# Attention by pairs of heads: both heads' rotary scores in half of the rows each

**Profiler page.** One profiled execution on the slowest core, in us unless ns is written; L12 is line 12 of the kernel. 1 busy time (PEld: TensorE's weight loads), 2 busy tenths in 40 slices (PEclk: granted clock), 3 DMA queues, 4 the chain that ended last, 5 costly groups with the idle time before them and its releaser, 6 DMA issues.

```text
span 3456.6 us, 47210 instructions
## 1 busy us (share of the span) xinstructions
PE 3179.6 (92%) x20134; PEld 2659.4 (77%) x20134; DVE 1462.8 (42%) x2137; ACT 1062.3 (31%) x1433; POOL 185.5 (5%) x285
## 2 busy tenths in 40 slices
PE   5699899989899997879999899999999999999988
PEld 2488788866677986767988677886877998986777
DVE  3499852344434221192243454323334332244443
ACT  1333333222324212123232343323333323322322
POOL 1033330000000000000000000000000000000000
PEclk7899999999999998899999999999999999999999
DMA  9899985511364687785652555565443443421132
GB/s 357 312 334 353 316 295 210 199 57 37 110 214 165 219 219 196 271 321 216 219 192 79 178 200 190 183 215 195 163 167 118 132 125 121 136 88 37 37 124 96
DMA packets 288096, 639.18 MB, mean 185 GB/s; under 512 B 21280, under 2 KB 54192, under 8 KB 277264
## 3 DMA queue, kind: packets, MB, share of 16 engines
q1 hardware_dynamic: 262896, 524.58, 44.0%
q0 software_dynamic: 24992, 111.59, 9.4%
HBM read 561.01 MB, written 75.04 MB: 184 GB/s over the span
## 4 chain that ended last, share of the span: by engine, by line
PE 67%; DVE 8%; DMA 7%; PEld 7%; issue 4%; ACT 3%; PEldq 2%; DVEq 1%; ACTq 0%; POOL 0%; SPq 0%; POOLq 0%
PE bank L302 35%; PE bank L306 21%; PE bank L331 4%; DMA raw<-in_ada_w 3%; PEld bank L770 2%; DMA raw<-in_s_w_in 2%; PEld bank L764 2%; DVE arena L1996 1%; DVE w_lo L406 1%; DMA raw<-in_mla_w_in 1%; DVE arena L2425 1%; DMA s_in_dram<-arena 1%; PEld bank L820 1%; PE bank L609 1%; ACT hT_hi L456 1%
## 5 line engine op out<-in xcount | busy, mean ns | idle before, releaser
L406 DVE TENSOR_TENSOR w_lo<-raw,w_hi 128x2048 fp32r<-128x2048 f32 (+3 forms) x364 | 619.0, 1717 | 1216.3 <-ACTq L400 1212.5
L302 PE MATMUL bank<-hT_hi,w_hi 128*128 128x384 f32 (+1 forms) x2608 | 904.1, 347 | 56.9 <-DVEq L407 35.7
L399 ACT ACTIVATE w_hi<-raw 128x2048 fp32r<-128x2048 f32 (+3 forms) x364 | 521.5, 1452 | 1300.8 <-PE bank L302 670.6
L302 PE MATMUL bank<-hT_lo,w_hi 128*128 128x384 f32 (+1 forms) x2608 | 887.4, 340 | 0.0
L302 PE MATMUL bank<-hT_hi,w_lo 128*128 128x384 f32 (+1 forms) x2608 | 886.8, 340 | 0.0
L302 PEld LDWEIGHTS bank<-hT_hi,w_hi 128*128 128x128 f32 (+1 forms) x2608 | 493.7, 189 | 129.1 <-issue 82.2
L302 PEld LDWEIGHTS bank<-hT_lo,w_hi 128*128 128x128 f32 (+1 forms) x2608 | 493.9, 189 | 1.5
L302 PEld LDWEIGHTS bank<-hT_hi,w_lo 128*128 128x128 f32 (+1 forms) x2608 | 493.2, 189 | 1.4
L306 PE MATMUL bank<-w_hi,hT_hi 128*128 128x512 f32 x1056 | 424.7, 402 | 12.5 <-DVE hT_lo L460 12.2
L306 PE MATMUL bank<-w_lo,hT_hi 128*128 128x512 f32 x1056 | 419.5, 397 | 0.0
L306 PE MATMUL bank<-w_hi,hT_lo 128*128 128x512 f32 x1056 | 419.4, 397 | 0.0
(11 more groups left out here) (324 smaller groups left out, 2739.8 us busy)
## 6 DMA issues: line engine op xcount, KB each, us to landing
raw<-in_ada_w SPq DMA_DIRECT2D x192, 1024.0 KB, 5.3
raw<-in_mla_w_in SPq DMA_DIRECT2D x64, 768.0 KB, 7.4
raw<-in_gla_w_in SPq DMA_DIRECT2D x48, 1024.0 KB, 7.5
raw<-in_mla_w_in SPq DMA_DIRECT2D x40, 1024.0 KB, 7.0
raw<-in_mla_w_out SPq DMA_DIRECT2D x32, 1024.0 KB, 5.3
raw<-in_s_w_in SPq DMA_DIRECT2D x32, 1024.0 KB, 7.5
s_out_dram<-arena POOLq DMA_DIRECT2D x32, 512.0 KB, 5.8
s_in_dram<-arena POOLq DMA_DIRECT2D x16, 1024.0 KB, 9.1
```

The lines of the kernel that those rows point to most:

```text
L302: mm = nc.tensor.matmul(banks[m][0:width, 0:TOK], wp[:, slot, k, at:at + width], hp[:, kt, :], start=(first and n == 0), stop=(last and n ...
L399: nc.scalar.activation(dst, src_, ACT.Copy)
L406: nc.vector.tensor_tensor(dst, src_, pick(w_hi, *part)[0], ALU.subtract)
```

**Old kernel.**

- median of 3 runs: 3464.74 us
- the profiled execution's own time: 3458.35 us
- its span: 3456.6 us
- mean granted TensorE clock: 0.966
- TensorE matmul (PE) busy: 3179.6 us, 92%
- TensorE weight load (PEld) busy: 2659.4 us, 77%
- VectorE (DVE) busy: 1462.8 us, 42%
- ScalarE (ACT) busy: 1062.3 us, 31%
- chain that ended last, by engine: PE 67%, DVE 8%, DMA 7%, PEld 7%, issue 4%

**Reference program.**

```python
def mla_keys_values(ckv, krope, w_ukv):
    kv = (ckv @ w_ukv).reshape(b, t, MLA_HEADS, QK_NOPE + V_HEAD)     # 16 heads, 128 + 128
    k_nope, v = jnp.split(kv, [QK_NOPE], axis=-1)
    k_rope = jnp.broadcast_to(krope[:, :, None, :], (b, t, MLA_HEADS, QK_ROPE))   # 64, one for all heads
    return jnp.concatenate([k_nope, k_rope], axis=-1), v
...
    sc = jnp.einsum('bqhd,bkhd->bhqk', qi, k).astype(jnp.float32) * scale
    p = jax.nn.softmax(sc, axis=-1).astype(v.dtype)
    return jnp.einsum('bhqk,bkhd->bqhd', p, v)
...
    return (o.reshape(b, t, MLA_WIDTH) * jax.nn.silu(gate)) @ w_out
```

**Modification.** TensorE's, ScalarE's and VectorE's attention programs go by pairs. Scores of both heads are computed in one group with one drain; in each query tile the two plain products come first and then the two rotary products, each over 64 rows, from a key tile that is copied whole (no zeros). Maxima and sums have a place for each head of the pair. ScalarE now copies pieces 1 and 3, VectorE pieces 0 and 2, and the order of the work within a pair is new.

```diff
@@ -491,7 +491,7 @@
         rope_tmp = view(tmp0 + 6272, 2, LAT)
 
         kT = view(tmp0, 2, 2, KEYS)
-        kr_pad = view(tmp0 + 2048, 2, KEYS)
+        kr_both = view(tmp0 + 2048, KEYS)
         ckvT = view(tmp0 + 2048, 4, KEYS)
         v_sb = scratch[:, 10240:12288].rearrange("p (b t v) -> p b t v", b=2, t=4)
         o_sb = view(0, NT, D)
@@ -520,8 +520,8 @@
         glu_ready = sem("glu_ready")
         x_added = sem("x_added")
         rs = small[:, 3:6]
-        mx = small[:, 8:16]
-        sm = small[:, 16:24]
+        mx = [small[:, 8 + 3 * hh:11 + 3 * hh] for hh in range(2)]
+        sm = [small[:, 16 + 3 * hh:19 + 3 * hh] for hh in range(2)]
         eps_c = small[:, 63:64]
         ada_pick = small[:, 48:50]
 
@@ -737,7 +737,7 @@
         def copy_piece(eng, l, pair, j):
 
             unit, copy = {"act": (nc.scalar, act_copy), "dve": (nc.vector, nc.vector.tensor_copy)}[eng]
-            if j % 2 != (eng == "dve"):
+            if j % 2 != (eng == "act"):
                 return
             unit.wait_ge(kv_ready, 32 * nth(l) + 4 * pair + j + 1)
             if j < 2:
@@ -775,41 +775,35 @@
                         mm.then_inc(chunk_used, 1)
                 nc.tensor.drain().then_inc(kv_ready, 1)
 
-            def scores(h):
-
-                pe.wait_ge(kv_copied, 2 * base + 4 * (h // 2) + 2)
-                if h >= 2:
-                    pe.wait_ge(exps_ready, base + h - 1)
+            def scores(pair):
+
+                pe.wait_ge(kv_copied, 2 * base + 4 * pair + 2)
+                if pair:
+                    pe.wait_ge(exps_ready, base + 2 * pair)
                 for t in range(3):
                     a, b = seen(t)
-                    out = score_bank(h, t)
-                    nc.tensor.matmul(out, qn[:, h, t * P:(t + 1) * P], kT[:, (h // 2) % 2, h % 2, a:b],
-                                     start=True, stop=False)
-                    nc.tensor.matmul(out, qr[:, h // 2, t * P:(t + 1) * P], kr_pad[:, h % 2, a:b],
-                                     start=False, stop=True)
+                    at = slice(t * P, (t + 1) * P)
+                    for hh in range(2):
+                        nc.tensor.matmul(score_bank(hh, t), qn[:, 2 * pair + hh, at], kT[:, pair % 2, hh, a:b],
+                                         start=True, stop=False, skip_group_check=True)
+                    for hh in range(2):
+                        rows = slice(hh * ROPE, (hh + 1) * ROPE)
+                        nc.tensor.matmul(score_bank(hh, t), qr[rows, pair, at], kr_both[rows, a:b],
+                                         start=False, stop=True, skip_group_check=True)
                 nc.tensor.drain().then_inc(scores_ready, 1)
 
-            pe.wait_ge(ckv_lo_ready, 4 * nth(l) + 4)
-            for j in range(4):
-                piece(0, j)
-            scores(0)
-            for h in range(HEADS):
-                n, pair, hh = base + h, h // 2, h % 2
-                if h + 1 < HEADS:
-                    scores(h + 1)
-                if pair + 1 < 8:
-                    piece(pair + 1, 2 * hh)
-                pe.wait_ge(probs_ready, n + 1)
-
-                p = p_sb[:, hh]
+            def turn_probs(h):
+                pe.wait_ge(probs_ready, base + h + 1)
+                p = p_sb[:, h % 2]
                 for kk in range(3):
                     for t in (1, 2):
                         at = (kk % 2) * LAT + (t - 1) * P
                         nc.tensor.transpose(banks[4 + kk // 2][:, at:at + P], p[:, t, kk * P:(kk + 1) * P], ident[:, :])
                 nc.tensor.transpose(banks[5][:, LAT:LAT + P], p[:, 0, 0:P], ident[:, :])
                 nc.tensor.drain().then_inc(probsT_ready, 1)
-                if pair + 1 < 8:
-                    piece(pair + 1, 2 * hh + 1)
+
+            def weighted_sum(h):
+                n, pair, hh = base + h, h // 2, h % 2
                 pe.wait_ge(probsT_copied, 2 * (n + 1))
                 pe.wait_ge(kv_copied, 2 * base + 4 * pair + 4)
                 if h:
@@ -820,6 +814,28 @@
                     nc.tensor.matmul(banks[6][:, CTX:TOK], v_[:, 1 + kk, :], pT[:, 1 + kk, :],
                                      start=(kk == 0), stop=(kk == 2))
                 nc.tensor.drain().then_inc(heads_ready, 1)
+
+            pe.wait_ge(ckv_lo_ready, 4 * nth(l) + 4)
+            for j in range(4):
+                piece(0, j)
+            scores(0)
+            for pair in range(8):
+                more = pair + 1 < 8
+                if more:
+                    piece(pair + 1, 0)
+                if pair:
+                    weighted_sum(2 * pair - 1)
+                if more:
+                    piece(pair + 1, 1)
+                turn_probs(2 * pair)
+                if more:
+                    piece(pair + 1, 2)
+                weighted_sum(2 * pair)
+                turn_probs(2 * pair + 1)
+                if more:
+                    piece(pair + 1, 3)
+                    scores(pair + 1)
+            weighted_sum(HEADS - 1)
 
 
 
@@ -940,23 +956,28 @@
                 for t in range(3):
                     a, b = seen(t)
                     nc.scalar.activation(p_sb[:, h % 2, t, 0:b - a], score_bank(h, t), ACT.Exp, scale=SM_SCALE,
-                                         bias=mx[:, t:t + 1], accum_out=sm[:, t:t + 1])
+                                         bias=mx[h % 2][:, t:t + 1], accum_out=sm[h % 2][:, t:t + 1])
                 nc.scalar.drain().then_inc(exps_ready, 1)
 
-            for j in (0, 2):
-                copy_piece("act", l, 0, j)
-            split_pair("act", l, 1)
-            exps(0)
-            for h in range(HEADS):
-                if h + 1 < HEADS:
-                    exps(h + 1)
-                if h // 2 + 1 < 8:
-                    copy_piece("act", l, h // 2 + 1, 2 * (h % 2))
+            def probsT_copy(h):
                 act.wait_ge(probsT_ready, base + h + 1)
                 act_copy(pT[:, 1:3, :], banks[4][:, :].rearrange("p (a b) -> p a b", a=2))
                 nc.scalar.drain().then_inc(probsT_copied, 1)
-                if h % 2 and h < 14:
-                    split_pair("act", l, (h + 3) // 2)
+
+            for j in (1, 3):
+                copy_piece("act", l, 0, j)
+            split_pair("act", l, 1)
+            for pair in range(8):
+                exps(2 * pair)
+                exps(2 * pair + 1)
+                if pair + 1 < 8:
+                    copy_piece("act", l, pair + 1, 1)
+                probsT_copy(2 * pair)
+                if pair + 1 < 8:
+                    split_pair("act", l, pair + 2)
+                probsT_copy(2 * pair + 1)
+                if pair + 1 < 8:
+                    copy_piece("act", l, pair + 1, 3)
             act.wait_ge(heads_done, base + HEADS)
             split_h("act")
 
@@ -1086,31 +1107,27 @@
                 dve.wait_ge(ckv_hi_ready, 4 * nth(l) + kt + 1)
                 nc.vector.tensor_tensor(ckv_lo[:, kt, :], ckvT[:, kt, :], ckv_hi[:, kt, :], ALU.subtract).then_inc(ckv_lo_ready, 1)
             nc.vector.drain()
-            nc.vector.memset(kr_pad, 0.0)
-            nc.vector.drain()
-            for hh in range(2):
-                rows = slice(hh * ROPE, (hh + 1) * ROPE)
-                nc.vector.tensor_copy(kr_pad[rows, hh, :], krT[rows, :])
+            nc.vector.tensor_copy(kr_both, krT)
 
             dve.wait_ge(stored, 32 * (nth(l) + 1))
             base = 16 * nth(l)
 
             def maxes(h):
-                dve.wait_ge(scores_ready, base + h + 1)
+                dve.wait_ge(scores_ready, 8 * nth(l) + h // 2 + 1)
                 for t in range(3):
-                    nc.vector.reduce_max(mx[:, 4 + t:5 + t], score_bank(h, t), AX.X)
+                    nc.vector.reduce_max(mx[h % 2][:, t:t + 1], score_bank(h, t), AX.X)
                 nc.vector.drain()
-                nc.vector.tensor_scalar(mx[:, 0:3], mx[:, 4:7], -SM_SCALE, None, ALU.mult)
+                nc.vector.tensor_scalar(mx[h % 2], mx[h % 2], -SM_SCALE, None, ALU.mult)
                 nc.vector.drain().then_inc(maxes_ready, 1)
 
             def normalize(h):
                 dve.wait_ge(exps_ready, base + h + 1)
-                nc.vector.reciprocal(sm[:, 4:7], sm[:, 0:3])
+                nc.vector.reciprocal(sm[h % 2], sm[h % 2])
                 nc.vector.drain()
                 for t in range(3):
                     a, b = seen(t)
                     p = p_sb[:, h % 2, t, 0:b - a]
-                    nc.vector.tensor_scalar(p, p, sm[:, 4 + t:5 + t], None, ALU.mult)
+                    nc.vector.tensor_scalar(p, p, sm[h % 2][:, t:t + 1], None, ALU.mult)
                 nc.vector.drain().then_inc(probs_ready, 1)
 
             def gate_head(h):
@@ -1118,26 +1135,30 @@
                 nc.vector.tensor_tensor(h32[:, h, :], banks[6][:, 0:TOK], gateT[:, h, :], ALU.mult)
                 nc.vector.drain().then_inc(heads_done, 1)
 
-            for j in (1, 3):
-                copy_piece("dve", l, 0, j)
-            split_pair("dve", l, 1)
```

(33 more changed lines are left out.)

**Effect.** The edit hardly moved the run time (-0.25%).

The changed kernel takes 3455.18 us (median of 17 runs) against 3465.03 us for the kernel before in the same rounds: ratio 0.9975, 95% interval 0.9963 to 0.9986. It is 9.85 us faster, about half of the 20 us that were forecast, inside the stated range. The profiled execution took 3449.31 us, with a span of 3447.5 us, 9.1 less than before.

The account below looks back on a forecast made before the run. TensorE's own list of products was taken to bound both attention stages. Drains 6.4 plus rotary pairing 12 minus layer ends 2 gave 16 us, 28 with full pairing, weighted to 20: 3444 us, range 3433 to 3458.

Parts of the forecast that it names:

- TensorE sets the pace in the attention: Both attention stages: TensorE bounds them, busy 191.6 of 213 us and 191.4 of 207, VectorE only 95 and 87.
- The softmax stayed hidden: Attention: a head's softmax hides behind the next pair's key and value products, VectorE ready about 1 us or more early.
- the fear that the 2.29 us split of weights on VectorE would make TensorE wait: Before a value piece's copy: TensorE waits some 2 us in each of 16 pairs, about 3479 us; slower 0.05.
- Eight drains less a layer: Score groups in attention: eight of sixteen closing drains per layer go, 0.40 us each, 6.4 us in all.
- A quarter of the rotary time: Rotary score products: only the middle two of four half-row instructions overlap, saving 0.75 of 3.0 us a pair, 12 in all.
- with full pairing: Rotary score products: all halves pair up as in a long run, saving 1.5 us a pair; whole gain then 28 us.
- The ends of a layer: Last pair of each attention layer: no pieces hide its softmax, losing 1 us a layer, perhaps less; 2 us subtracted.
- The weighting: Whole kernel: between 16 us and 28 us with full pairing, weighted toward the first, giving 20 us.
- The gain should stay.: After the attention: what follows is again bound by TensorE, so the gain should stay.

**Why the prediction was right in direction and twice too large.**

**The main cause.** The change makes the kernel faster because each pair of heads in the two attention stages costs TensorE 25.05 us instead of 25.88. With rotary products over all rows again, and all else as changed, a pair took 25.55 us and the kernel 3463.05: so 0.33 us a pair comes from the new order and from the scores of two heads in one group with one drain, and 0.50 from the half-row products. Over 16 pairs that is 13.3 us; the two stages were 7.1 and 6.5 us shorter in the trace. The gain is half of the forecast because changes between full-row and half-row products take back most of what the half rows free, and because some 4 us are lost again in a later stage.

**TensorE sets the pace in the attention.** Right. It was busy 188 of 207 us in layer 3's stage after the change as well, and each change in its list of products moved the kernel about as the pair's length says. The softmax stayed hidden, and the fear that the 2.29 us split of weights on VectorE would make TensorE wait did not come true. In the changed kernel's trace VectorE had copied the value piece by 777.27 us, while TensorE was at its transposes until 777.66, 0.4 us later:

```profile
776.58 0.69 DVE L747 COPY scratch<-bank 128x512 f32<-128x512 f32 x1
777.39 0.27 PE L802 MATMUL bank<-ident,arena 128*128 128x128 f32 x1
```

**Eight drains less a layer, 0.40 us each, 6.4 in all.** About right: 0.33 a pair, 5.3 in all, measured with the full-row kernel (this figure holds what the new order brings or costs beside them).

**A quarter of the rotary time, 0.75 us a pair, 12 in all; with full pairing 24.** This is the term that failed: the mechanism was wrong in both its halves, and the size came out at 0.50 a pair, 8.0 in all. The forecast let only the middle two of four half-row instructions overlap. In fact all of them run two by two, even in groups of four (0.92 us for four against 1.56 for full rows; four more in the same group add 0.64), which frees the full 1.5 us a pair. But each turn from full rows to half rows and back costs time, and there are three a pair. The prediction had no such term: it took the pace from a long run of half-row products, where a turn weighs little. With the turns cut from three to two and to one a pair, the pair fell from 25.05 to 24.63 and 24.24 us and the kernel from 3455.2 to 3450.1 and 3445.2: 0.42 and 0.39 us a turn. Of the 1.0 us between the 1.5 freed and the 0.50 that came out, 0.19 is left for the last turn, whose way back falls on the closing drain (an estimate). With the two heads' products parted, so that nothing pairs and there are six turns, a pair took 27.68 us and the kernel 3501.4, slower than before the change. That is 2.13 us a pair over full rows, and five turns of 0.39 and one of 0.19 would make 2.14. That the term was off by no more than a third is luck: too little pairing and no turns are errors of opposite sign. The Trainium skill, TensorEngine Tiling (Array Packing), Key Properties, says that a change of the tiling mode, and not just of the tile, drains TensorE; the cost of each turn here agrees with it. The same skill's page TensorE: Matmul & The Clock Gate, Part 3, The mechanism, says that products in different row groups overlap; in the timeline the two products' instructions start 6 to 7 ns apart, which agrees with that.

**The ends of a layer, 2 us lost.** Too much: 13.7 us in the two stages against 13.3 from 16 pairs leaves no loss to be seen.

**The weighting.** The sum itself was 16 us; the forecast was raised to 20 for the chance of full pairing. Full pairing came, with a cost that took back two thirds of it. In the attention the change brought 13.7 us, so 6 of the some 10 us missed lie here.

**"The gain should stay."** This step failed too. In the trace 7.0 us were lost again in the state-space layer's output steps, which took 82.6 us instead of 75.6 with the same code; 2.2 us gained ahead of the attention, for no reason found, covered part of it. By the medians, 9.85 of 13.7 us stayed. It isn't one slow trace alone: two traces of the kernel before gave 75.6 and 75.1 us, six of kernels with the new order 78.8 to 82.6. In the changed kernel 4.2 of the 7.0 us are TensorE working longer at a lower granted clock (0.92 against 0.98), and 3.7 are longer stops in which it waits for nothing recorded (9.0 us against 5.3); a wait for VectorE that is 1.0 us shorter takes the rest off. The clock is not the steady part: a kernel of the new order with 15 empty instructions ahead of the attention had 0.98 here and as much busy time as the kernel before, and still 9.3 us of stops, 78.8 us in all, and 3451.7 us for the kernel, within the noise of the changed one. The stops took 6.7 to 10.2 us in the six traces of the new order against 3.1 and 5.3. Nearly all of them lie at one in 256 of TensorE's records and end 1.2 to 1.5 us after a packet of the instruction queue, which fits a wait for instructions; no run varied that. Why that wait is longer after the change stays open.

**What to carry to other kernels.**

Two half-row products side by side take the time of one, but only if they are neighbours. A turn between full-row and half-row products costs 0.4 us here, by estimate as much as a full-row product of some 240 columns (384 took 0.645 us): gather the half-row products in long runs before counting the gain, and close each sum of a bank before another starts in it. A pace read from a long uniform run doesn't hold for short mixed groups; count the transitions. And where a later stage packs many short instructions, check its length again after any change upstream: with its own code the same it took 75.1 to 82.6 us here.

**What the runs showed of the hardware.**

- Pairing of half-row float32 products was complete in groups as short as four instructions. A turn to them and back cost 0.42 and 0.39 us where one was taken out, 0.36 on average over six a pair, and about 0.19 by estimate where the way back fell on a drain.
- A half-row product without a partner is no cheaper than a full-row one: a plain and a rotary product took 1.68 us with one turn in it, two full-row ones 1.29, and the difference is that of a turn.
- With a first product in one part of a bank put between the first and the last product of a sum in another part of it, the outputs came out wrong; with each sum of a bank closed before the next began they were right. The Trainium skill, PSUM — Partial Sum Buffer, The four PSUM rules, says that a first product clears the marks of the whole bank in the partitions it writes, so that the open sum is overwritten and not added to; the wrong outputs fit that.
- In a stage of short products TensorE stopped for up to 2.8 us with nothing to wait for in the profile. Of 51 stops of more than 0.2 us in eight traces, 50 lay 256 TensorE records or a multiple apart, at some of these places in one trace and at others in the next, and ended 1.2 to 1.5 us after a 16 KB packet of the instruction queue.
